# Second block's experts: token rows stored to DRAM, fetched by an indexed transfer and turned, in place of a one-hot product

## The diff under test

GpSimd stores the four tiles of normalized rows `xn` to a DRAM buffer, `rows_x`, once per layer, as soon as they are ready. For each pair of experts TensorE computes the list of the pair's 128 token numbers (`list_rows2`, a product of `sel` with one column), VectorE turns it into integers (`list2`), and GpSimd issues an indexed transfer that brings these 128 rows of 1024 values from `rows_x` into one SBUF buffer, `xg2`. TensorE then turns the rows in eight 128 x 128 transposes (`turn_rows2`), four at each place where half a gather stood. The list of the next pair is made between the gate and the up products of the first expert of the current pair; its turns stand where the gather stood. Beside this, several of the semaphores for small loads at the start and in the first block are merged into `const_in` and `rows_in`, so that waits on one of them become waits on all (two examples below; the others are alike).

```diff
@@ -322,6 +322,8 @@
         of_token = [area(14288 + i, 1).bitcast(I32) for i in range(2)]
         to_row = [area(14290 + i, 1).bitcast(I32) for i in range(2)]
         row_gate = area(14304, NE1)
+        xg2 = area(9216, 1024)
+        of_token2 = area(14288, 1).bitcast(I32)
         vals = area(10240, NE1 * T * 4)
         y_rows = split(area(0, 2 * T * D), t=T)
         place = area(10752, 128)
@@ -793,6 +796,23 @@
                 pool.wait_ge(wo2_mm.sem, wo2_mm.at(6 * T, l))
                 pool.nop(nofuse=True)
                 pool.dma_start(tables[:, 0:SECOND_N], a["second_const"]).then_inc(second_in.sem, 16)
+                for t in range(T):
+                    pool.wait_ge(fnm["x"].sem, fnm["x"].at(t + 1, l))
+                    pool.nop(nofuse=True)
+                    pool.dma_start(rows_x[t * P:(t + 1) * P, :], xn[:, t, :]).then_inc(rows2_in.sem, 16)
+                pool.wait_ge(rows2_in.sem, rows2_in.at(16 * T, l))
+                pool.nop(nofuse=True)
+
+                def gather2(it):
+
+                    pool.wait_ge(listed2.sem, it + 1)
+                    pool.nop(nofuse=True)
+                    pool.indirect_dma_start(xg2, None, rows_x, bass.IndirectOffsetOnAxis(of_token2, 0),
+                                            bounds_check=S - 1, oob_is_err=False).then_inc(gathered2.sem, 16)
+
+                gather2(l * (NE2 // 2))
+                with pool.Fori(1, NE2 // 2) as pair:
+                    gather2(l * (NE2 // 2) + pair)
             pool.wait_ge(layer_done.sem, 1 + LAYERS)
             pool.dma_start(fin_g, a["final_norm_2"].partition_broadcast(P)).then_inc(fin_in.sem, 16)
 
@@ -896,14 +916,20 @@
                                        start=(k == 0), stop=(k == K - 1))
                 return mm
 
-            def gather(X, it, part=None):
-
-                pe.wait_ge(X["sel"].sem, X["sel"].at(it + 1))
-                for c in range(K) if part is None else range(4 * part, 4 * part + 4):
-                    mm = product(bank[c // 4][:, c % 4 * P:c % 4 * P + P],
-                                 [(xn[:, t, c * P:(c + 1) * P], sel[:, t, :]) for t in range(T)])
-                if part != 0:
-                    mm.then_inc(X["gath"].sem, 1)
+            def list_rows2(it):
+
+                pe.wait_ge(ex2["sel"].sem, it + 1)
+                product(bank[0][:, 0:1], [(sel[:, t, :], token[:, t:t + 1]) for t in range(T)])\
+                    .then_inc(list2_mm.sem, 1)
+
+            def turn_rows2(it, half):
+
+                if half == 0:
+                    pe.wait_ge(gathered2.sem, (it + 1) * 16)
+                for c in range(4):
+                    k = 4 * half + c
+                    mm = pe.transpose(bank[half][:, c * P:(c + 1) * P], xg2[:, k * P:(k + 1) * P], ident)
+                mm.then_inc(turned2.sem, 1)
 
             def turn_hidden(X, n, chunks):
                 pe.wait_ge(X["hid"].sem, X["hid"].at(n + 1))
@@ -1193,6 +1219,8 @@
                         for which in range(2):
                             if which and not j and not first:
                                 pe.wait_ge(X["selgT_ok"].sem, X["selgT_ok"].at(it))
+                            if which and not j and not last:
+                                list_rows2(it + 1)
                             for part in range(2):
                                 landed(2 * which + part)
                                 wide(bank[2 + which], part, [xs[:, k, C * j:C * j + C] for k in range(K)],
@@ -1200,14 +1228,14 @@
                         if not j and not first:
                             scatter(X, it - 1, range(T))
                         if j and not last:
-                            gather(X, it + 1, 0)
+                            turn_rows2(it + 1, 0)
                         turn_hidden(X, it * 2 + j, 4)
                         if j:
                             turn_gates(X, it)
                         if not j and not first:
                             scatter(X, it - 1, range(T, 2 * T))
                         if j and not last:
-                            gather(X, it + 1, 1)
+                            turn_rows2(it + 1, 1)
                         pe.wait_ge(X["hT_ok"].sem, X["hT_ok"].at(it * 2 + (j + 1)))
                         if j and not first:
                             pe.wait_ge(X["added"].sem, X["added"].at(it * 8))
@@ -1217,7 +1245,9 @@
                                                      for fh in range(2) for c in range(4)], 4)\
                                 .then_inc(X["dn"].sem, 1)
 
-                gather(ex2, l * (NE2 // 2))
+                list_rows2(l * (NE2 // 2))
+                for half in range(2):
+                    turn_rows2(l * (NE2 // 2), half)
                 pair2(0, first=True)
                 with pe.Fori(1, NE2 // 2 - 1) as pair:
                     pair2(pair)
@@ -1567,14 +1597,21 @@
                  .then_inc(X["sel"].sem, 1)
 
             def take_tokens(X, it, gain):
-                v.wait_ge(X["gath"].sem, X["gath"].at(it + 1))
                 for half in range(2):
+                    v.wait_ge(turned2.sem, it * 2 + (half + 1))
                     ins = v.tensor_tensor(xs[:, 4 * half:4 * half + 4, :], split(bank[half][:, :], k=4),
                                           spread(gain[:, 4 * half:4 * half + 4], 2, P), ALU.mult)
                 ins.then_inc(X["xs"].sem, 1)
 
+            def list2(it):
+
+                v.wait_ge(list2_mm.sem, it + 1)
+                v.nop(nofuse=True)
+                v.tensor_scalar(of_token2, bank[0][:, 0:1], -1.0, None, ALU.add).then_inc(listed2.sem, 1)
+
             def first_pair(X, it, gain):
                 choose(X, it, 0)
+                list2(it)
                 take_tokens(X, it, gain)
 
             def add_rows(X, it):
@@ -1592,6 +1629,8 @@
                 if not last:
                     v.wait_ge(X["selg"].sem, X["selg"].at(it + 1))
                     choose(X, it + 1, e + 2)
+                    v.wait_ge(turned2.sem, it * 2 + 2)
+                    list2(it + 1)
                 for j in range(2):
                     n = it * 2 + j
                     v.wait_ge(X["gu"].sem, (n + 1) * 4)
...
@@ -611,9 +614,9 @@
         @block.gpsimd
         def _(pool):
             pool.dma_start(pos_i, a["positions"].rearrange("a s -> (a s)").partition_broadcast(P))\
-                .then_inc(pos_in.sem, 16)
-            pool.dma_start(tables[:, 0:FIRST_N], a["first_const"]).then_inc(first_in.sem, 16)
-            pool.dma_start(base[:, :], a["base_const"]).then_inc(base_in.sem, 16)
+                .then_inc(const_in.sem, 16)
+            pool.dma_start(tables[:, 0:FIRST_N], a["first_const"]).then_inc(const_in.sem, 16)
+            pool.dma_start(base[:, :], a["base_const"]).then_inc(const_in.sem, 16)
             for i in range(LAYERS):
                 for c0, c1 in ((0, 2 * K), (3 * K, 27)):
                     pool.dma_start(all_cols[:, 33 * i + c0:33 * i + c1], a["gains"][i][:, c0:c1])\
@@ -641,14 +644,13 @@
                 for to, src, n in rows_moved("qk"):
                     pool.dma_start(moved[c % 3][to:to + n, :], qk1[src:src + n, c, :]).then_inc(moved_in[c % 3], 16)
             pool.wait_ge(proj1.sem, len(PROJ1))
-            pool.dma_start(sgu_g, a["sgu_ln_g"][0].partition_broadcast(P)).then_inc(sgu_in.sem, 16)
-            pool.dma_start(sgu_b, a["sgu_ln_b"][0].partition_broadcast(P)).then_inc(sgu_in.sem, 16)
-            pool.dma_start(wsT, a["w_spatialT"].rearrange("g s t -> s g t")).then_inc(ws_in.sem, 16)
-            pool.wait_ge(ws_in.sem, 16)
-            pool.wait_ge(base_in.sem, 16)
+            pool.dma_start(sgu_g, a["sgu_ln_g"][0].partition_broadcast(P)).then_inc(rows_in.sem, 16)
+            pool.dma_start(sgu_b, a["sgu_ln_b"][0].partition_broadcast(P)).then_inc(rows_in.sem, 16)
+            pool.dma_start(wsT, a["w_spatialT"].rearrange("g s t -> s g t")).then_inc(rows_in.sem, 16)
+            pool.wait_ge(rows_in.sem, 48)
+            pool.wait_ge(const_in.sem, 48)
             for g in range(8):
                 pool.tensor_tensor(wsT[:, g, :], wsT[:, g, :], upto, ALU.mult).then_inc(ws_masked.sem, 1)
-            pool.wait_ge(sgu_in.sem, 32)
             pool.wait_ge(g1_scale.sem, 1)
             for t in range(T):
                 x = g1[:, t, :]
...
```

More of the change, by code:

```diff
@@ L411, in build @@
         x_in = [sig(f"x_or_y_in{q}") for q in range(4)]
-        h_in, base_in, first_in, pos_in = (sig(n) for n in ("h_in", "base_in", "first_in", "pos_in"))
-        sgu_in, ws_in, bsp_in, ln1_in, ln2_in, rt1_in = (
-            sig(n) for n in ("sgu_in", "ws_in", "bsp_in", "ln1_in", "ln2_in", "rt1_in"))
+        h_in, const_in, rows_in = (sig(n) for n in ("h_in", "const_in", "rows_in"))
+        bsp_in, rt1_in = (sig(n) for n in ("bsp_in", "rt1_in"))
         sin_args, rope1, dve1, moved_clear = (sig(n) for n in ("sin_args", "rope1", "dve1", "moved_clear"))
@@ L435, in expert_signals @@
             return {name: sig(f"{name}{n}") for name in (
```

(24 more changed lines are left out.)

## The computation

```python
def expert_choice_ffn(xn, w_router, w_gate, w_up, w_down):
    B, S, D = xn.shape                                    # 1, 512, 1024
    cap = EC_CAPACITY * S // N_EXPERTS                    # 64
    aff = jax.nn.softmax((xn @ w_router).astype(jnp.float32), axis=-1)
    g, idx = lax.top_k(aff.swapaxes(1, 2), cap)
    bidx = jnp.arange(B)[:, None, None]
    xs = xn[bidx, idx]                                    # the gather that the change is about
    hid = jax.nn.silu(jnp.einsum('becd,edf->becf', xs, w_gate)) * jnp.einsum('becd,edf->becf', xs, w_up)
    y = jnp.einsum('becf,efd->becd', hid, w_down) * g[..., None].astype(xn.dtype)
    return jnp.zeros_like(xn).at[bidx, idx].add(y)

def second_block(x, ...):
    for l in range(2):
        h = h + attention_part(rms_norm(h, attn_norm[l])) # three kinds of attention, projections
        h = h + expert_choice_ffn(rms_norm(h, ffn_norm[l]), w_router[l], w_gate[l], w_up[l], w_down[l])
    return rms_norm(h, final_norm)
```

## Where the time went without the edit

| | us |
|---|---|
| median of 3 runs | 2228.4 (2226.97 to 2231.54) |
| profiled execution, its own time | 2232.1 |
| profiled execution, span | 2230.4 |
| TensorE busy (matmul) | 2013.7 (90%) |
| VectorE busy | 630.0 (28%) |
| ScalarE busy | 410.3 (18%) |
| GpSimd busy | 233.5 (10%) |

### Its profile

The page is one execution under the profiler, slowest core; times in us unless marked ns, Lnnn a source line. Parts: engine busy times, 40 slices in busy tenths (PEclk is TensorE's granted clock), DMA queues, the critical chain, the costliest instruction groups (busy, mean ns, idle before and its releaser), DMA issues.

```text
span 2230.4 us, 23958 instructions
## 1 busy us (share of the span) xinstructions
PE 2013.7 (90%) x8764; PEld 933.4 (42%) x8764; DVE 630.0 (28%) x1239; ACT 410.3 (18%) x846; POOL 233.5 (10%) x288
## 2 busy tenths in 40 slices
PE   8999788887299999599999999799998699999996
PEld 3444343332144544344444443345543344444442
DVE  3124511110542663401111111253644211111112
ACT  1032011111111650111111101212632011011111
POOL 5003011110021150000000000021340000000000
PEclk9999989998699999799999999899999799999998
DMA  9031359999512110299999999522202499999995
GB/s 346 22 142 50 132 219 429 428 422 366 194 46 94 39 34 2 103 429 430 432 431 432 431 432 425 186 72 90 34 2 99 172 430 430 432 431 431 431 432 245
DMA packets 72466, 581.44 MB, mean 261 GB/s; under 512 B 10192, under 2 KB 14352, under 8 KB 39232
## 3 DMA queue, kind: packets, MB, share of 16 engines
q1 hardware_dynamic: 58608, 547.64, 58.8%
q0 software_dynamic: 12688, 28.54, 4.3%
q10 hardware_dynamic: 1088, 4.19, 0.5%
HBM read 572.60 MB, written 12.58 MB: 262 GB/s over the span
## 4 chain that ended last, share of the span: by engine, by line
PE 58%; issue 26%; DMA 9%; DVE 4%; ACT 1%; POOL 1%; SPq 0%; DVEq 0%; POOLq 0%; ACTq 0%
PE bank L805 25%; PE bank L894 14%; DMA ring<-in_w_gate_up 5%; PE bank L887 3%; PE bank L837 3%; PE bank L869 2%; PE bank L928 2%; PE bank L848 2%; PE bank L946 1%; PE bank L824 1%; DMA ring<-in_w_up 1%; DMA arena<-rows_x,arena 1%; PE bank L813 1%; DMA arena<-in_rpb 1%; DVE h L1848 0%
## 5 line engine op out<-in xcount | busy, mean ns | idle before, releaser
L894 PE MATMUL bank<-ring,arena 128*64 128x512 f32 x3072 | 668.4, 593 | 7.0 <-DVE arena L1572 2.9
L894 PEld LDWEIGHTS bank<-ring,arena 128*64 128x64 f32 x3072 | 217.4, 137 | 441.6 <-issue 427.6
L887 PE MATMUL bank<-ring,arena 128*64 128x512 f32 x768 | 184.2, 633 | 36.2 <-DMA ring<-in_w_gate_up 24.7
L805 PE MATMUL bank<-xT_or_o,ring 128*128 128x512 f32 (+1 forms) x480 | 208.2, 592 | 0.0
L805 PE MATMUL bank<-ring,xT_or_o 128*128 128x512 f32 (+1 forms) x512 | 207.7, 566 | 0.0
L1599 DVE TENSOR_TENSOR arena<-arena,bank 128x512 f32<-128x512 f32 x32 | 22.0, 688 | 608.3 <-PE bank L894 608.3
L805 PE MATMUL bank<-arena 128*128 128x128 f32 (+4 forms) x1228 | 175.8, 300 | 5.5 <-DVE arena L1566 4.8
L805 PEld LDWEIGHTS bank<-arena 128*128 128x128 f32 (+1 forms) x1228 | 151.8, 198 | 46.7 <-issue 42.6
L805 PEld LDWEIGHTS bank<-ring,xT_or_o 128*128 128x128 f32 x512 | 97.0, 190 | 107.3 <-issue 90.4
L805 PEld LDWEIGHTS bank<-xT_or_o,ring 128*128 128x128 f32 (+1 forms) x480 | 88.5, 185 | 117.2 <-issue 116.7
L887 PEld LDWEIGHTS bank<-ring,arena 128*64 128x64 f32 x768 | 62.3, 145 | 146.8 <-issue 145.7
(11 more groups left out here) (275 smaller groups left out, 1601.5 us busy)
## 6 DMA issues: line engine op xcount, KB each, us to landing
ring<-in_w_down SPq DMA_DIRECT2D x80, 2048.0 KB, 16.9
ring<-in_w_gate SPq DMA_DIRECT2D x64, 2048.0 KB, 18.4
ring<-in_w_up SPq DMA_DIRECT2D x64, 2048.0 KB, 21.4
ring<-in_w_gate_up SPq DMA_DIRECT2D x32, 2048.0 KB, 20.9
ring<-in_w_in SPq DMA_DIRECT2D x8, 2048.0 KB, 20.6
ring<-in_w_out SPq DMA_DIRECT2D x6, 2048.0 KB, 19.1
arena<-rows_y ACTq DMA_DIRECT2D x4, 1024.0 KB, 8.9
tables<-in_second_const POOLq DMA_DIRECT2D x3, 1248.0 KB, 13.1
```

Source lines behind the costliest of these rows:

```text
L805: mm = pe.matmul(o, lhs, rhs, start=(i == 0), stop=(i == len(pairs) - 1))
L887: mm = pe.matmul(o[C * n:C * n + C, :], lhs, rhs, start=(i == 0), stop=(i == len(pairs) - 1))
L894: mm = pe.matmul(o[C * half:C * half + C, :], lhs[k], krows[s0 + part][:, k - 4 * part, half * 512:(half + 1) * 512], start=(k == 0), stop ...
```

## Forecast, written ahead of the run

The prediction took weight transfers to set the end of the second block's expert stage, with TensorE's time just hidden under them. From 2228.4 us, 20 us for the gathers and 3 us for late first reloads gave 2251 us, range 2236 to 2267.

## Timing with the edit

Slower: a run takes 0.96% more time than it did.

The changed kernel takes 2250.9 us (median of 4 runs, 2248.4 to 2255.1) against 2230.0 us (2227.0 to 2232.4) for the kernel before in the same session: slower, ratio 1.0096 with a 95% interval of 1.0075 to 1.0118, that is 17 to 26 us.

The account below looks back on a forecast made before the run.

Parts of the forecast that it names:

- What bounds the stage: Second block's experts: TensorE and DMA engines (432 GB/s) both look full, the six preloaded slots' lead runs out, transfers set the end.
- the rival that the prediction called the strongest: Second block's experts: TensorE's releases pace the 432 GB/s stream, so 5 us for each of 16 pairs return, 2150 us; faster: 0.10.
- What the change adds: Second block's weight stream: gathers of 0.52 MB, seven per layer, add 7.3 MB over two layers, taken as 20 us.
- The price of the bytes: Gathers' 7.3 MB: 17 us at 432 GB/s or 25 us at the software queue's 297 GB/s; 20 us taken.
- The store of the rows: Selection of tokens: storing 2.1 MB per layer costs nothing, as the transfers are nearly idle there.
- What TensorE is spared: Each pair of second-block experts: 5 us off TensorE, which then waits for weights instead.
- The start of a layer: List, issue, flight and turns take about the 9.38 us of products; TensorE less warm, first reload 1 to 2 us late, 3 us in all.
- The total: Whole kernel: 2228.4 + 20 + 3 = 2251 us, range 2236 to 2267; slower 0.86.

## Review

### Why the prediction was right

The main cause of the result: the gathers add 7.3 MB to a stream of weights that already ran at its full 431 GB/s, and the two expert stages grew by the time of these bytes, 17.5 us, while the time taken off TensorE turned into waits for weights.

**What bounds the stage: right.** The prediction said that the weight transfers and TensorE are both full in the second block's experts, that the lead of the six preloaded slots is just used up by the end of a layer, and that the transfers set the end. The runs show both sides of the balance. With a quarter less of each weight load the kernel before gained only 0.18% (2224.7 us), with 57.3 us a pair as before: TensorE had almost no slack. With TensorE relieved and no extra transfers the time was 2230.8 us, a ratio of 1.0008 (0.9998 to 1.0017): the transfers had none either. The moved rate stood at 431 GB/s in every kernel with full loads, whether TensorE was full or waited 10% of the time. So the rival that the prediction called the strongest, a stream paced by TensorE's releases (2150 us), is out. Whether the 431 GB/s are the limit of the DMA engines, whose busy share was 1.01, or of what they read and write, no run separates; gathers and weights use both. The Trainium skill, "DMA: Bandwidth & Descriptors", section "Where 436 GB/s comes from", gives a ceiling of 435 GB/s for the 16 ports into SBUF; this case agrees, with 431. "HBM Reference", section "Specifications (TRN2)", in the Trainium skill says that a core that streams alone gets well above its share of 358 GB/s, about 425. Here one core alone got 431 from HBM, slightly more.

**What the change adds: right, and this is the main cause.** Each gather moves 0.524 MB through the engines that carry the weights; seven of a layer's eight fall into the full stream. That makes 7.3 MB, 17.0 us at 431 GB/s. The two stages grew by 9.1 and 8.4 us, 17.5 us together (463.9 and 463.1 us against 454.8 and 454.7), and a pair in the middle went from 57.3 to 59.6 us, which is 25.7 MB at 431 GB/s. The bytes of the gather are 1.25 us of these 2.3 us (59.60 against 58.35 us without it). The rest is no loss in the stage: before, the six preloaded slots let TensorE run for a while faster than the loads came, and that lead was used up by the end. Two runs isolate the bytes of the gathers: without these 14 gathers, everything else of the change in place, the stages are back at 454.5 us and the kernel at 2230.8 us; with the gathers made but the old one-hot product in use, the kernel takes 2252.9 us, as the changed one does (2250.9). The gathers are issued by GpSimd and the weights by SyncE, and that gives no separate capacity: the gather took 11 us to land beside the stream, against less than 4.8 us in the idle start of a layer, and the pair grew by its bytes. The Trainium skill states it in "DMA: Bandwidth & Descriptors", section "Issuing engines are not separate DMA queues": transfers of all issuing engines run on the same 16 engines and interleave. The traces agree.

**The price of the bytes: somewhat too high.** The sum took 20 us, between 17 us (at the stream's rate) and 25 us (at the average price of the software queue, 297 GB/s). The lower end was the right one, 17.5 us. The queue's average before is made of smaller packets, 28.54 MB in 12688, 2.2 KB each. Its added 12.58 MB in 3456 packets, 3.6 KB each, took 5.7% of 2246.7 us less 4.3% of 2230.4 us, about 32 us, or 391 GB/s (a rough figure, as the shares are rounded). That the packets' size makes the difference was not tested.

**The store of the rows: right.** It was to cost nothing by the prediction, since it falls into the selection of tokens. In the first layer it was issued at 892 to 897 us, before the experts' first products at 940 us, and the kernel with the store but without 14 gathers took 2230.8 us against 2229.0 us.

**What TensorE is spared: right, and worth nothing.** The prediction said about 5 us a pair, turned into waits for weights. With the loads cut to three quarters it measured 57.3 against 52.7 us a pair, 4.6 us, and 63 us for the whole kernel. At full loads it became waits: 11 us of waits for weights in a pair, seen from TensorE's weight loads, where there were none, and 5.8 us in which no product ran.

**The start of a layer: right in kind, half the size.** The prediction said that TensorE would enter the experts less warm, that is at a lower clock, which makes the first reload late by 1 to 2 us per layer, 3 us in all. The chain of list, issue, flight and turns took 9.8 us in the first layer (928.99 to 938.81 us) where the products took 9.4. TensorE then entered the experts at half clock (0.50, which is 1.2 GHz). In both kernels the granted clock stood at 0.50 when the selection ended. Before, it rose during the 9.4 us of products; now TensorE was busy for 3.8 of 10 us there, and the clock was still 0.50 when the experts' products began. The windows, the first of the kernel before, the other two of the changed kernel (stretch and length, busy of PE, PEld, DVE, ACT, POOL; last the granted clock, DMA share and GB/s):

```profile
935.00:940.50 5.50, 5.48 (x48) 5.29 (x47) 0.00 (x0) 0.00 (x0) 0.00 (x0) 0.98 0.01 3
...
929.00:939.00 10.00, 3.83 (x16) 3.34 (x16) 1.01 (x3) 0.00 (x0) 1.08 (x1) 0.50 0.17 52
...
939.68:941.50 1.82, 1.82 (x6) 0.60 (x8) 1.15 (x2) 0.00 (x0) 0.00 (x0) 0.50 0.00 0
```

From the first of the experts' products to the first reload were 5.7 us (939.68 to 945.36 us), and before 3.8 us (941.95 to 945.79 us). From the last turns of the token selection to the first reload the change cost 1.7 us in the first layer (20.3 against 18.65 us) and nothing in the second (19.6 in both), where the one-hot products had themselves run slower (10.34 us).

**The total.** 17.5 us in the stages and 1.7 us at their starts are 19.2 us, where 20 + 3 = 23 us were forecast. The medians differ by 20.9 us (17 to 26 by the interval of the ratio). That 2251 us was forecast and 2250.9 us measured is partly luck: both terms were too high, and the kernel before, timed beside the changed one, took 2230.0 us instead of the 2228.4 us from which the sum started. The profiled executions differ by only 16.3 us, since the changed one was 2.1 us ahead when it reached the selection of the first layer and gained 0.9 us between the layers. That is no effect of the change that can be shown: two profiles in which that part of the kernel is the same, before with full and with three-quarter loads, reach their first reload at 945.8 and 942.1 us. What the merged semaphores do by themselves was not tried; the kernel without the 14 gathers has them too, and it was not told apart from the kernel before.

### What to carry to other kernels

Work moved from an engine to a transfer is free only where the transfers have room: compute the bytes of one period, divide by the measured rate of the full stream, and compare with the period before counting any gain. When two resources are both near 100%, relieving one returns nothing, and each byte added to the other is paid in full (here 0.52 MB a pair, 1.25 us). The same change was worth 63 us once a quarter of the weight bytes was gone, so here it belongs behind a change that makes the weights smaller, not before it.

### What was not expected of the hardware

A row gather by an indexed transfer of 128 rows of 4 KB cost the full weight stream no more than its bytes: 14 gathers took 17.5 us where 7.34 MB at the stream's 431 GB/s are 17.0 us, so no price of its own for the random rows or for the software queue could be seen. That holds for this size of row alone. The rate of the stream also did not depend on how deep its queue was: with TensorE waiting, the loads were issued earlier and took a median of 24.5 and 25.4 us to land for gate and up, instead of 18.4 and 21.4 us, and the rate stayed at 431 GB/s. The loads of the whole kernel, before and then changed:

```profile
ring<-in_w_gate SPq DMA_DIRECT2D x64, 2048.0 KB, 18.4
ring<-in_w_up SPq DMA_DIRECT2D x64, 2048.0 KB, 21.4
...
ring<-in_w_gate SPq DMA_DIRECT2D x64, 2048.0 KB, 24.5
ring<-in_w_up SPq DMA_DIRECT2D x64, 2048.0 KB, 25.4
```

The gathers of the changed kernel from 960 to 1400 us, which landed in 11.1 us in the median:

```profile
arena<-rows_x,arena POOLq DMA_INDIRECT x6, 11.1
```
